# Query, key and two branches' gates as three-pass products, in a two-layer encoder trunk

## What was changed

The query and key tiles and the gates of branches 0 and 1 become three-pass products: ScalarE writes the highs of their blocks into buffers of their own, VectorE writes the lows into `ring_lo`, in turns placed among the convolution, the head steps and the attention steps. The rounded input of the early stage keeps its buffer through the mixers, so that its second making (`late_inputs`) goes. The two off-diagonal decay blocks of a head are no longer written by VectorE with a clamp at 0; ScalarE reads them out of PSUM and adds the bias inside the exponential. The first branch writes `mix` directly, without zeroing and adding. Four more convolution steps are done ahead of the head steps.

```diff
 # TensorE
             def query_key(l, t):
-                j = 17 + t // 2
-                if t % 2 == 0:
-                    wait_block(pe, l * LAYER0_ROUNDS, j)
+                j = EARLY_BLOCKS + t // 2
...
-                chain(bank(4 + t % 4, 0, SEQ), tile_w(j, t % 2),
-                      [xn[:, k, :] for k in range(KT)]).then_inc(s_pj, 1)
+                for k in range(KT):
+                    if k % 4 == 0 and t % 2 == 0:
+                        pe.wait_ge(s_ql, l * (2 * QK_BLOCKS) + (t + k // 4 + 1))
+                    at = k * COLS + t % 2 * P
+                    hi = k % 4 * COLS + t % 2 * P
+                    m = three(bank(4 + t % 4, 0, SEQ),
+                              (qk_slot(j, k // 4)[:, hi:hi + P], ring_lo[:, j % RING, at:at + P]),
+                              (xhi[:, k, :], xlo[:, k, :]), k == 0, k == KT - 1)
+                m.then_inc(s_pj, 1)
 # branch_tile
-                chain(bank(6 + m_ % 2, SEQ, SEQ), tile_w(j, m_ % 2), [xn[:, k, :] for k in range(KT)]).then_inc(s_br, 1)
+                for k in range(KT):
+                    if k % 4 == 0 and m_ % 2 == 0:
+                        pe.wait_ge(s_gl, l * (2 * HB * 4) + (b * KT + m_ + k // 4 + 1))
...
+                    m = three(bank(6 + m_ % 2, SEQ, SEQ),
+                              (gate_slot(m_ // 2, k // 4)[:, hi:hi + P], ring_lo[:, j % RING, at:at + P]),
+                              (xhi[:, k, :], xlo[:, k, :]), k == 0, k == KT - 1)
+                m.then_inc(s_br, 1)
 # ScalarE
+            def query_key_highs(l, j):
...
+                for u in range(2):
+                    act.activation(qk_slot(j, u), ring[:, j % RING, u * UNIT:u * UNIT + UNIT], ACT.Copy).then_inc(s_qh, 1)
+            def gate_highs(l, n):
...
             def decay(l, hh, g):
-                act.activation(ex[:, g, :, :], ex[:, g, :, :], ACT.Exp).then_inc(s_ex, 1)
+                act.activation(ex[:, g, 0:4, :], ex[:, g, 0:4, :], ACT.Exp)
+                act.activation(ex[:, g, 4, :], bank(g, P, P), ACT.Exp, bias=nb[:, g, 4:5])
+                act.activation(ex[:, g, 5, :], bank(g, 2 * P, P), ACT.Exp, bias=nb[:, g, 5:6]).then_inc(s_ex, 1)
 # VectorE
+            def query_key_lows(l, n):
+                for i in range(n):
...
+                    dve.wait_ge(s_qh, l * (2 * QK_BLOCKS) + (u + 1))
+                    dve.tensor_tensor(ring_lo[:, j % RING, at:at + UNIT], ring[:, j % RING, at:at + UNIT],
+                                      qk_slot(j, u % 2), ALU.subtract).then_inc(s_ql, 1)
+            def gate_lows(l, n):
...
             def ssm_heads(l):
-                        for b, (row, col) in enumerate(((0, 0), (1, 4), (1, 1), (2, 2), (2, 5), (3, 3))):
-                            i = dve.tensor_scalar(ex[:, g, b, :], bank(g, row * P, P), nb[:, g, col:col + 1], 0.0,
+                        for b in range(4):
+                            i = dve.tensor_scalar(ex[:, g, b, :], bank(g, b * P, P), nb[:, g, b:b + 1], 0.0,
                                                   ALU.add, ALU.min)
                     head_mix(l, hh, n, 0)
+                    query_key_lows(l, 1)
                     head_mix(l, hh, n, 1)
+                    query_key_lows(l, 1)
                     if hh < 2:
-                        conv(l, CONV_LATE + 14 * hh, CONV_LATE + 14 * hh + 14)
+                        conv(l, CONV_LATE + 12 * hh, CONV_LATE + 12 * hh + 6)
+                    query_key_lows(l, 1)
+                    if hh < 2:
+                        conv(l, CONV_LATE + 12 * hh + 6, CONV_LATE + 12 * hh + 12)
                     elif hh == 2:
                         conv_center(l)
                     else:
                         conv_scale(l)
+                    query_key_lows(l, 3 if hh % 2 else 1)
                     for g in range(SSM_GROUPS):
                         head_y(l, hh, n, g)
 # ssm_out ends with gate_lows(l, 0), gate_lows(l, 1); after every second gate tile of a pair:
+                    if k % 2:
+                        gate_lows(l, 4 * i + 2 * half + k // 2 + 2)
 # ahead of the head steps
-                dve.memset(mix[:, :, :], 0.0).then_inc(s_mz, 1)
-                conv(l, 8 * EARLY_BLOCKS - 88, CONV_LATE)
+                conv(l, 8 * EARLY_BLOCKS - 88, CONV_LATE - 16)
+                qk_made = [0]
+                query_key_lows(l, 4)
+                conv(l, CONV_LATE - 16, CONV_LATE)
                 ssm_scores(l)
                 ssm_heads(l)
```

More of the change, by code:

```diff
@@ L132 @@
 UNITS = ATT_HEADS * TT
-CONV_LATE = CT * CONV_K - 28
+CONV_LATE = CT * CONV_K - 24
+QK_SLOTS = 4
+QK_BLOCKS = PROJ_BLOCKS - EARLY_BLOCKS
+GATE_BLOCK = (0, 2, 3, 5)
 HP = ATT_HEADS // 2
@@ L155, in trunk_program @@
         xn = sb("xn", [P, KT, SEQ])
-        mix = sb("mix", [P, KT, SEQ])
+        xhi = sb("xhi", [P, KT, SEQ], F32R)
+        xlo = sb("xlo", [P, KT, SEQ], F32R)
         pk = sb("params_sb", [P, PK])
         cst = sb("constants_sb", [P, CK])
+        with nc.sbuf_tensor("query_key_high", [P, QK_SLOTS, UNIT], F32R) as qhi:
+            pass
+        mix = sb("mix", [P, KT, SEQ])
         gs = sb("gs", [P, 2, SEQ])
         gt = sb("gt", [P, 2, SEQ])
-        with nc.sbuf_tensor("xn_low", [P, KT, SEQ], F32R) as xnl:
+        with nc.sbuf_tensor("gate_high_c", [P, UNIT], F32R) as ghc:
             pass
         xbcp = sb("xbcp", [P, XT, SEQ + 2 * SPAD])
+        with nc.sbuf_tensor("gate_high_b", [P, UNIT], F32R) as ghb:
+            pass
         glu = sb("glu", [P, CT, SEQ + 2 * PAD])
@@ L185, in trunk_program @@
         sc = msb("sc", [P, SSM_GROUPS, 6, P])
-        msb("hidden_low_room", [P, 2, 4, P])
         dts = msb("dts", [P, 8, TT * DT])
@@ L221, in trunk_program @@
         mixers.close()
-        xhi = sb("xhi", [P, KT, SEQ], F32R)
+        gha = sb("gate_high_a", [P, 2, UNIT], F32R)
         whi = sb("whi", [P, SLOTS, UNIT], F32R)
         wlo = sb("wlo", [P, SLOTS, UNIT], F32R)
-        xlo = sb("xlo", [P, KT, SEQ], F32R)
+        mlo = sb("mix_low", [P, KT, SEQ], F32R)
         hhi = sb("hhi", [P, 2, 2, SEQ], F32R)
@@ L326, in trunk_program @@
         s_bt = sem("gated_tile")
-        s_mz = sem("mix_zeroed")
         s_bm = sem("mix_tile_ready")
@@ L333, in trunk_program @@
         s_ed = sem("early_unit_lo")
+        s_qh = sem("query_key_unit_hi")
+        s_ql = sem("query_key_unit_lo")
+        s_gh = sem("gate_unit_hi")
+        s_gl = sem("gate_unit_lo")
         s_eih = sem("early_input_hi")
@@ L414, in ple_round, with qk_slot, gate_slot @@
             return LAYER0_ROUNDS + MIX_ROUNDS + 1 if l else MIX_ROUNDS + DENSE_ROUNDS
-        def xn_high(k):
-            return (hhi if k < KT // 2 else hlo)[:, k % 4 // 2, k % 2, :]
+        def qk_slot(j, u):
+            return qhi[:, (2 * (j - EARLY_BLOCKS) + u) % QK_SLOTS, :]
+        def gate_slot(n, u):
+            return (ghb[:, :] if u else gha[:, 0, :]) if n % 2 == 0 else (ghc[:, :] if u else gha[:, 1, :])
         def proj_tiles(j):
@@ L540, in first_block @@
                         for half in range(2):
-                            m = three(bank(half, 0, SEQ), weights(0, k, half * P, P), (xn_high(k), xlo[:, k, :]),
+                            m = three(bank(half, 0, SEQ), weights(0, k, half * P, P), (xhi[:, k, :], xlo[:, k, :]),
                                       k == 0, k == KT - 1)
@@ L558, in feature_major @@
                         product(bank((t + half) % 4, 0, SEQ), j,
-                                lambda k: (weights(j, k, half * P, P), (xn_high(k), xlo[:, k, :])), half == 0)
+                                lambda k: (weights(j, k, half * P, P), (xhi[:, k, :], xlo[:, k, :])), half == 0)
                 def token_major(j, t):
@@ L566, in token_major @@
                         product(bank((t + tt) % 4, 0, COLS), j,
-                                lambda k: ((xn_high(k)[:, sl], xlo[:, k, sl]), weights(j, k, 0, COLS)), tt == 0)
+                                lambda k: ((xhi[:, k, sl], xlo[:, k, sl]), weights(j, k, 0, COLS)), tt == 0)
                 first_block()
@@ L680, in head_y @@
                     pe.wait_ge(s_mm, l * SSM_HEADS + (2 * hh + g + 1))
-                    for tt, parts in enumerate((((0, 0), (3, 0), (4, 1)), ((1, 0), (2, 1), (5, 1)))):
+                    for tt, parts in enumerate((((0, 0), (2, 0), (5, 1)), ((4, 0), (1, 1), (3, 1)))):
                         lo = hh * 64 + g * 256
@@ L714, in branch_tile @@
                 out_j = PROJ_BLOCKS + 3 * (m_ // 4) + 1
-                j = out_j + (1 if m_ % 4 >= 2 else -1)
-                if m_ % 2 == 0:
-                    wait_block(pe, r, j)
+                j = out_j + (1 if m_ % 4 >= 2 else -1) + BRANCH_BLOCKS * b
                 if m_ % 4 == 0:
@@ L724, in branch_tile @@
                       [ybr[:, b * CT + c, :] for c in range(CT)])
-                chain(bank(6 + m_ % 2, SEQ, SEQ), tile_w(j, m_ % 2), [xn[:, k, :] for k in range(KT)]).then_inc(s_br, 1)
+                for k in range(KT):
+                    if k % 4 == 0 and m_ % 2 == 0:
```

(109 more changed lines are left out.)

## The computation

```python
for l in range(DEPTH):
    xn = rmsnorm(h, norm_mix[l])
    u = xn @ w_in[l]
    branches = (attention_branch(u[..., :OFF_CONV], ...),      # query, key, value: 3 groups x 8 heads x 64
                conformer_branch(u[..., OFF_CONV:OFF_SSM], ...),
                ssd_branch(u[..., OFF_SSM:OFF_FNET], ...),     # decay = exp(segment sums), per head
                fourier_branch(u[..., OFF_FNET:], ...))
    mixed = jnp.zeros_like(h)
    for i, br in enumerate(branches):
        mixed = mixed + jax.nn.sigmoid(xn @ w_gate[l, i] + b_gate[l, i]) * br
    h = h + mixed @ w_out[l]
    xn = rmsnorm(h, norm_ffn[l])
    h = h + (swiglu(xn, ...) if l % 2 == 0 else moe_swiglu(xn, ...))
    h = h + jax.nn.sigmoid(h @ ple_gate[l]) * (p[l] @ ple_proj[l])
return rmsnorm(h, final_norm)
```

## Baseline

| | |
|---|---|
| median of 3 runs | 2279.71 us |
| profiled execution: its time, its span | 2284.74 us, 2283.1 us |
| TensorE busy (matmuls) | 2225.2 us, 97% |
| VectorE busy | 1625.1 us, 71% |
| ScalarE busy | 1233.4 us, 54% |
| mean granted TensorE clock | 0.986 of full speed |
| chain that ended last | TensorE 96%, VectorE 2%, DMA 1%, ScalarE 1% |

### Profiler output for the unedited kernel

The page is one execution under the profiler, slowest core; times in us unless marked ns, Lnnn a source line. Parts: engine busy times, 40 slices in busy tenths (PEclk is TensorE's granted clock), DMA queues, the critical chain, the costliest instruction groups (busy, mean ns, idle before and its releaser), DMA issues.

```text
span 2283.1 us, 36054 instructions
## 1 busy us (share of the span) xinstructions
PE 2225.2 (97%) x12960; PEld 1968.9 (86%) x12960; DVE 1625.1 (71%) x2506; ACT 1233.4 (54%) x1666; POOL 37.9 (2%) x60
## 2 busy tenths in 40 slices
PE   6999999989998999999989999999999999999997
PEld 6998888989998999888988888888888888888886
DVE  3985434664445795433657988898898989888985
ACT  4521323444444431322546777777777777777773
POOL 0000110000000000010000000000000000000000
PEclk9999999999999999999998999999999999999998
DMA  6533443445543533433535999899898999898982
GB/s 234 181 111 131 128 138 126 165 192 184 181 163 119 179 131 128 139 134 102 204 147 224 354 346 356 337 355 358 338 378 331 353 350 353 346 355 338 356 322 81
DMA packets 76496, 539.40 MB, mean 236 GB/s; under 512 B 8655, under 2 KB 8655, under 8 KB 12536
## 3 DMA queue, kind: packets, MB, share of 16 engines
q1 hardware_dynamic: 72620, 525.04, 60.7%
q0 software_dynamic: 3584, 12.58, 2.0%
q10 hardware_dynamic: 204, 0.54, 0.1%
HBM read 537.03 MB, written 1.10 MB: 236 GB/s over the span
## 4 chain that ended last, share of the span: by engine, by line
PE 96%; DVE 2%; DMA 1%; ACT 1%; issue 0%; SPq 0%; DVEq 0%; ACTq 0%
PE ps L795 23%; PE ps L797 23%; PE ps L796 22%; PE ps L508 21%; PE ps L737 2%; PE ps L962 1%; PE ps L991 1%; PE ps L749 1%; PE ps L673 1%; PE ps L514 1%; DVE xn L1545 0%; DVE rstd L1539 0%; DMA constants_sb<-constants 0%; DMA ring<-w_ple 0%; PE ps L625 0%; DVE wlo L1894 0%
## 5 line engine op out<-in xcount | busy, mean ns | idle before, releaser
L1894 DVE TENSOR_TENSOR wlo<-ring,whi 128x1024 fp32r<-128x1024 f32 x746 | 872.8, 1220 | 145.5 <-ACT whi L1367 143.8
L1367 ACT ACTIVATE whi<-ring 128x1024 fp32r<-128x1024 f32 x746 | 749.2, 1054 | 139.0 <-PE ps L797 132.0
L797 PE MATMUL ps<-whi,xlo 128*128 128x512 f32 (+1 forms) x1160 | 426.1, 367 | 0.0
L795 PE MATMUL ps<-whi,xhi 128*128 128x512 f32 x904 | 362.6, 401 | 1.5 <-DVE xlo L2020 1.5
L796 PE MATMUL ps<-wlo,xhi 128*128 128x512 f32 x904 | 352.7, 390 | 0.0
L508 PE MATMUL ps<-xn,ring 128*128 128x256 f32 x1280 | 283.9, 379 | 0.0
L508 PEld LDWEIGHTS ps<-xn,ring 128*128 128x128 f32 x1280 | 242.4, 190 | 32.5
L796 PE MATMUL ps<-xlo,whi 128*128 128x256 f32 x896 | 257.2, 287 | 0.0
L797 PEld LDWEIGHTS ps<-whi,xlo 128*128 128x128 f32 x1160 | 218.7, 189 | 36.1
L795 PE MATMUL ps<-whi,hhi 128*128 128x512 f32 (+1 forms) x576 | 218.8, 380 | 0.0
L795 PE MATMUL ps<-xhi,whi 128*128 128x256 f32 x736 | 210.8, 286 | 6.6 <-DVE xlo L1904 5.2
(11 more groups left out here) (244 smaller groups left out, 3396.0 us busy)
## 6 DMA issues: line engine op xcount, KB each, us to landing
ring<-w_experts SPq DMA_DIRECT2D x340, 1024.0 KB, 5.0
ring<-w_mixers SPq DMA_DIRECT2D x114, 1024.0 KB, 4.9
ring<-w_dense SPq DMA_DIRECT2D x33, 1024.0 KB, 4.8
ring<-w_ple SPq DMA_DIRECT2D x10, 1024.0 KB, 4.9
bias<-bias_rows POOLq DMA_DIRECT2D x16, 384.0 KB, 4.7
cvfa<-bias_rows POOLq DMA_DIRECT2D x16, 384.0 KB, 4.4
constants_sb<-constants SPq DMA_DIRECT2D x1, 1048.0 KB, 8.7
h<-x_in SPq DMA_DIRECT2D x1, 1024.0 KB, 5.9
```

The costliest lines, as they stand in the source:

```text
L795: pe.matmul(dst, lhs[0], rhs[0], start=first, stop=False, skip_group_check=True)
L797: return pe.matmul(dst, lhs[1], rhs[0], start=False, stop=last, skip_group_check=True)
L1367: act.activation(whi[:, slot, :], ring[:, j % RING, lo:lo + UNIT], ACT.Copy).then_inc(s_wh, 1)
L1894: dve.tensor_tensor(wlo[:, slot, :], ring[:, j % RING, lo:lo + UNIT], whi[:, slot, :], ALU.subtract).then_inc(s_wl, 1)
```

## A guess before measuring

The prediction took TensorE to bound both mixer stages, with VectorE becoming the query-key limit. About 6 us from each stage a layer, 2 x 12, gave 24 us off 2279.7: 2256 us, range 2242 to 2268.

## Measured

Change in run time: -0.95%.

The kernel takes 2256.2 us (median of 4 executions, 2255.79 to 2268.22) against 2279.63 before (median of 4); the ratio is 0.9905, 95% interval 0.9884 to 0.9927. The profiled execution has a span of 2254.7 us against 2283.1. That profile of before was one of the slower executions (2284.74 us), so the two traces differ by 28 us where the medians differ by 23.4.

What follows compares the result with a forecast made beforehand.

Steps and rivals of the forecast that it cites:

- That the products are faster and TensorE bounds both stages: Query-key and attention stages: TensorE sets the time; a three-pass product takes 0.067 us less, 43 us if TensorE never waits.
- That VectorE becomes the limit of the query-key stage and halves the gain there (6 of 13 us a layer): Query-key stage: VectorE has some 97 us of work, tiles wait for low parts, about 6 of 13 us a layer stay.
- That the attention stage keeps about 6 of 8.6 us a layer: Attention stage: VectorE's 19.5 us more fits; about 6 of 8.6 us stay, rest lost to later start and subtractions before softmax.
- That nothing moves outside the mixers: Rest of the kernel, experts included: the sum had only the two mixer stages, 2 x 12 us, and no other term.

## Looking back

### Why the prediction was right in time and direction, and where its steps were off

The main cause of the measured 23.4 us: TensorE makes the 640 products of query, key and two branches' gates in 0.353 us where the plain form took 0.432, in stages that it bounds; the experts, slowed by moved buffers, gave 11.6 us back. With plain products put back and all else of the change kept, the query-key stage returned to 114.1 us, exactly the time before, from 103.1; the kernel took 2288.29 us, 0.36% more than before the change. That the total came out at the forecast 2256 us is luck, since errors cancelled: the mixers won 32 us, not 24, some 3 us more came from other stages, and the experts, which were taken as unchanged, lost 11.6.

- **That the products are faster and TensorE bounds both stages: held.** The price was off: the forecast made a product 0.067 us cheaper. The early stage that it read, where three-pass matmuls start 120 ns apart, gives 0.072 (0.36 us against 0.432); on the new buffers they start 117 to 118 ns apart, and the gain is 0.079 us, 51 us in all and not 43.
- **That VectorE becomes the limit of the query-key stage and halves the gain there (6 of 13 us a layer): failed.** VectorE's load was forecast well (some 97 us; it is busy for 91.9 of the stage's 103.1), but a load near the stage's length was taken for a limit. The subtractions fill time in which VectorE had been idle (45.9 of 114.1 us). Tiles do wait for their lows, as forecast, but only four times in a layer, 3.7 us from start to start where 7 were forecast, and the stage won 11.0 of 15.2 us. With the subtractions cut to 64 of 1024 columns, which takes 25 us off VectorE, these waits were gone and the stage fell only from 103.1 to 100.4 us.
- **That the attention stage keeps about 6 of 8.6 us a layer: near in size, wrong in reason.** It kept 4.9 of 10.1. Not VectorE's subtractions but ScalarE's two highs of 1.05 us took most of the rest, 4.3 of 5.2 us: they stood ahead of the copy of the probabilities, and TensorE's value products, which nothing had held up before, waited for it. With the highs and their subtractions behind that copy the stage fell from 137.7 to 133.4 us and the kernel took 2248.77 us (ratio 0.9856 against 0.9905 for the change as it stood). The other 0.9 us are not traced.
- **That nothing moves outside the mixers: failed; no term of the sum stood for it.** The experts went from 1004.1 to 1015.7 us at the same matmuls and the full granted clock. The change kept the rounded input through the mixers and for that moved `xhi` and `xlo` to another place; the 512-column matmuls of the up projections that read `xhi` then started 232 ns apart in the median, and those that read `xlo` 235, where both had been 227, while the down projections, whose operands kept their neighbours, stayed at 227. With the experts' inputs put back beside the weights' highs and lows, and nothing else changed, the stage took 1004.1 us again. With the plain products back and the new places kept, it stayed at 1015.7.

The Trainium skill ("TensorE: Matmul & The Clock Gate", "Wait — 56ns, not 53.3ns?") puts back-to-back matmuls of 512 columns at about 215.7 ns at the full clock. The experts' matmuls of 512 columns started 227 and 232 ns apart at a granted clock of 1.00, so they do not agree with it. The same page of the Trainium skill ("Step-by-step: what each phase is for") says that loading the next weights doesn't steal read bandwidth from the running matmul, since TensorE has two read ports. In the up projections the input is the loaded operand, and moving it alone changed the start-to-start time of the matmuls that stream the weights; that is more than the sentence lets one expect, and here the measurement decides.

What stays open is which relation of places costs the 5 ns: no run varied the distance of the buffers, only put two of them back. Whether both repairs add up wasn't tried either; they act in different stages, so some 20 us together (11.6 and 2 x 4.3) is an estimate.

### What to carry to other kernels

An engine whose added work nearly fills a stage is not yet its limit: ask which in-order queue has an item that the bounding engine reads, and what now stands ahead of that item. Two highs of 1.05 us ahead of a copy cost 4.3 us a layer here, 29 us of subtractions, placed where VectorE had been idle, cost 3.7. And when a change moves buffers, compare the start-to-start times of the matmuls in the stages it doesn't touch: 5 ns on each of some 2,700 matmuls took back a third of this gain.

### What the runs showed of the hardware

- The distance of successive matmuls of rounded highs and lows (float32r) depends on where their operands lie in the scratchpad. At 512 columns its median was 227 or 232 ns with the same shapes, both at a granted clock of 1.00, and putting the inputs back brought back 227. At 256 columns, in the dense part of layer 0, it became shorter with the move of `xhi` and `xlo` (the pass of highs by low inputs went from 120 to 116 ns, also at 1.00); no run put them back there.
- A transfer that takes longer to land can be an effect: with the slower up projections a 1 MB block landed 6.0 us after its issue in the median, with the faster ones 5.0, and moving the inputs alone switched both.
- The attention stage with three-pass gates and light subtractions ran at a mean granted clock of 0.93 in one profile (146.4 us; 0.96 and 143.0 us in layer 1), where the changed kernel's was 1.00 (137.7 us). No run here tells what set it off.
